# Half a product ahead of every step of a chunked scan, and its decay exponents in two fp32r products

**Profile.** One profiled execution on the slowest core, in us unless ns is written; L12 is line 12 of the kernel. 1 busy time (PEld: TensorE's weight loads), 2 busy tenths in 40 slices (PEclk: granted clock), 3 DMA queues, 4 the chain that ended last, 5 costly groups with the idle time before them and its releaser, 6 DMA issues.

```text
span 1183.9 us, 14458 instructions
## 1 busy us (share of the span) xinstructions
PE 1123.6 (95%) x5590; PEld 888.9 (75%) x5590; DVE 877.2 (74%) x1243; ACT 653.1 (55%) x875; POOL 71.3 (6%) x67
## 2 busy tenths in 40 slices
PE   5999999999999999999989999999999999999996
PEld 4889977788787676777767899667878776777765
DVE  4747796566876678998886488866659756899987
ACT  3343555555462477778443453655645516777863
POOL 3000000011200000001110000001212000000010
PEclk9999999999999999999999998999999999999998
DMA  8643343234452389997564425334336434899951
GB/s 309 211 157 108 122 165 135 79 143 143 154 194 101 132 319 357 376 365 288 164 190 159 154 86 193 121 114 143 109 106 213 153 130 164 344 362 368 370 184 71
DMA packets 79273, 229.50 MB, mean 194 GB/s; under 512 B 6304, under 2 KB 8736, under 8 KB 66912
## 3 DMA queue, kind: packets, MB, share of 16 engines
q1 hardware_dynamic: 76224, 219.90, 50.9%
q0 software_dynamic: 2688, 7.17, 2.1%
q10 hardware_dynamic: 288, 1.43, 0.3%
HBM read 227.43 MB, written 1.05 MB: 193 GB/s over the span
## 4 chain that ended last, share of the span: by engine, by line
PE 86%; ACT 5%; DVE 5%; DMA 3%; issue 1%; SPq 0%; DVEq 0%; ACTq 0%
PE bank L632 22%; PE bank L633 22%; PE bank L636 21%; PE bank L705 3%; PE bank L711 3%; PE bank L708 3%; ACT weight_hi L1210 2%; PE bank L766 2%; DVE weight_lo L1655 1%; PE bank L625 1%; PE bank L823 1%; PE bank L741 1%; PE bank L1007 1%; PE bank L946 1%; ACT L1182 1%
## 5 line engine op out<-in xcount | busy, mean ns | idle before, releaser
L1655 DVE TENSOR_TENSOR weight_lo<-ring,weight_hi 128x1024 fp32r<-128x1024 f32 x382 | 453.6, 1222 | 187.9 <-ACT weight_hi L1210 181.7
L1210 ACT ACTIVATE weight_hi<-ring 128x1024 fp32r<-128x1024 f32 x384 | 396.8, 1057 | 319.2 <-PE bank L633 218.3
L636 PE MATMUL bank<-weight_lo,hT 128*128 128x512 f32 (+1 forms) x576 | 226.7, 394 | 0.0
L632 PE MATMUL bank<-weight_hi,hT_lo 128*128 128x512 f32 x448 | 183.1, 409 | 11.8 <-DVE rt L1783 4.6
L633 PE MATMUL bank<-weight_hi,hT 128*128 128x512 f32 x448 | 179.6, 401 | 0.0
L636 PEld LDWEIGHTS bank<-weight_lo,hT 128*128 128x128 f32 x576 | 112.4, 195 | 26.0
L632 PEld LDWEIGHTS bank<-weight_hi,hT_lo 128*128 128x128 f32 x448 | 85.6, 191 | 35.8 <-issue 10.1
L632 PE MATMUL bank<-weight_hi,hS_lo 128*96 128x512 f32 x256 | 102.9, 402 | 2.7 <-DVE hS_lo L2051 2.3
L633 PE MATMUL bank<-weight_hi,hS 128*96 128x512 f32 x256 | 101.1, 395 | 0.0
L636 PE MATMUL bank<-weight_lo,hS 128*96 128x512 f32 x256 | 100.5, 393 | 0.0
L633 PEld LDWEIGHTS bank<-weight_hi,hT 128*128 128x128 f32 x448 | 85.7, 191 | 19.3
(11 more groups left out here) (287 smaller groups left out, 1872.2 us busy)
## 6 DMA issues: line engine op xcount, KB each, us to landing
ring<-in_w_in SPq DMA_DIRECT2D x68, 1024.0 KB, 7.4
ring<-in_exp_w_gate SPq DMA_DIRECT2D x32, 1024.0 KB, 4.8
ring<-in_exp_w_up SPq DMA_DIRECT2D x32, 1024.0 KB, 7.0
ring<-in_exp_w_down SPq DMA_DIRECT2D x32, 1024.0 KB, 6.2
ring<-in_w_branch SPq DMA_DIRECT2D x24, 1024.0 KB, 6.4
ring<-in_w_out SPq DMA_DIRECT2D x8, 1024.0 KB, 6.2
ring<-in_ple_w_gate SPq DMA_DIRECT2D x8, 1024.0 KB, 6.2
lnp<-in_ln_g POOLq DMA_DIRECT2D x6, 512.0 KB, 4.4
```

Source lines behind the costliest of these rows:

```text
L632: start = mm(out_, reduced(al), reduced(bh), start=first, stop=False)
L636: return start, mm(out_, reduced(ah), reduced(bl), start=False, stop=last)
L1210: nc.scalar.activation(reduced(hi), whole, ACT.Copy).then_inc(piece_rounded, 1)
L1655: V.tensor_tensor(reduced(lo), whole, hi, ALU.subtract).then_inc(remainder_ready["dve"], 1)
```

**Timings so far.**

- time, median of 3 runs: 1191.14 us
- the profiled execution's own time: 1186.01 us
- span of its trace: 1183.9 us
- TensorE matmul busy: 1123.6 us (95%)
- VectorE busy: 877.2 us (74%)
- ScalarE busy: 653.1 us (55%)
- GpSimd busy: 71.3 us (6%)
- TensorE's share of the chain that ended last: 86%
- granted clock of TensorE, mean: 0.986

**Computes.**

```python
a_cs = jnp.cumsum(dt_c * a.reshape(SSD_GROUPS, r), axis=2)
seg = a_cs[:, :, :, None] - a_cs[:, :, None]
decay = jnp.exp(jnp.where(causal[:, :, None, None], seg, -jnp.inf))
cb = jnp.einsum('bclgn,bcsgn->bclsg', cm, bm)
y_diag = jnp.einsum('bclsg,bclsgr,bcsgrp->bclgrp', cb, decay, x_dt)
...
y = y_diag + y_off + xh * d_skip
```

**Change tried.**

- Half of a product of another branch (two of its four pieces) now stands ahead of every round, where a whole one stood ahead of every second round. Rounding and remainders of the next unit follow the same halves.
- The last `y` moves behind the first piece of the next product, b_att1.
- `seg` swaps its operands. The mask `after`, copied once a layer as fp32r, is the stationary operand. The moving one is `upto` times the step decays, 512 columns for the four heads. The step decays are split in `dA_hi` and `dA_lo` on VectorE, and GpSimd writes one moving operand from each, so two fp32r matmuls of 512 columns take the place of four float32 ones of 128.
- The buffers of the new operands lie over memory that is dead by then.

```diff
-SSD_FILL = {1: ("z1", ("z", 1), 1), 3: ("g_att0", ("gate", 2), 0), 5: ("g_att1", ("gate", 3), 1),
-            7: ("b_att0", ("branch", 2), 0)}
+SSD_FILL = [("z1", ("z", 1), 1), ("g_att0", ("gate", 2), 0), ("g_att1", ("gate", 3), 1), ("b_att0", ("branch", 2), 0)]
...
# TensorE
                 for n, (g, c) in enumerate(SSD_ROUNDS):
-                    if n == 7:
+                    if n == 6:
                         pe.wait_ge(att_split, L + 1)
-                    if n in SSD_FILL:
-                        tokens(SSD_FILL[n][0], SSD_FILL[n][1], (att_hi, att_lo) if n == 7 else h2)
+                    name, unit, _ = SSD_FILL[g]
+                    tokens(name, unit, (att_hi, att_lo) if g == 3 else h2, pieces=(2 * c, 2 * c + 1))
...
-                    for r in range(SSD_R):
-                        last = mm(ps(("seg", n))[:, r * P:(r + 1) * P], segs[:, n % 2, r, :], upto,
-                                  start=True, stop=True)
-                    done(last, ("seg", n))
+                    if n == 0:
+                        pe.wait_ge(after_ready, L + 1)
+                    mm(ps(("seg", n))[:, :], reduced(after_r), reduced(segs_lo[:, n % 2, :]), start=True, stop=False)
+                    done(mm(ps(("seg", n))[:, :], reduced(after_r), reduced(segs_hi[:, n % 2, :]), start=False, stop=True),
+                         ("seg", n))
...
-                y(len(SSD_ROUNDS) - 1)
-                tokens("b_att1", ("branch", 3), (att_hi, att_lo))
+                tokens("b_att1", ("branch", 3), (att_hi, att_lo),
+                       lambda i: y(len(SSD_ROUNDS) - 1) if i == 0 else None)
...
# ScalarE
+                nc.scalar.activation(reduced(after_r), after, ACT.Copy).then_inc(after_ready, 1)
...
-                    if n in SSD_FILL:
-                        rounding(SPLIT_UNITS[SPLIT_UNITS.index(SSD_FILL[n][1]) + 1])
+                    g, c = SSD_ROUNDS[n]
+                    rounding(SPLIT_UNITS[SPLIT_UNITS.index(SSD_FILL[g][1]) + 1], (2 * c, 2 * c + 1))
...
# GpSimd
-                    nc.gpsimd.tensor_tensor(
-                        segs[:, n % 2, :, :], after.unsqueeze(1).broadcast_to([P, SSD_R, P]),
-                        dA[:, c, SSD_R * g:SSD_R * (g + 1)].unsqueeze(2).broadcast_to([P, SSD_R, P]),
-                        ALU.mult).then_inc(seg_built, 1)
+                    for dst, part in ((segs_hi, dA_hi), (segs_lo, dA_lo)):
+                        last = nc.gpsimd.tensor_tensor(
+                            reduced(dst[:, n % 2, :]).rearrange("p (r l) -> p r l", r=SSD_R),
+                            upto.unsqueeze(1).broadcast_to([P, SSD_R, P]),
+                            part[:, c, SSD_R * g:SSD_R * (g + 1)].unsqueeze(2).broadcast_to([P, SSD_R, P]), ALU.mult)
+                    last.then_inc(seg_built, 1)
...
# VectorE
-                V.tensor_tensor(dA[:, :, :], dtv[:, :, :], nega[:].unsqueeze(1).broadcast_to([P, TT, 16]),
-                                ALU.mult).then_inc(dA_ready, 1)
+                lk(V.tensor_tensor(dA[:, :, :], dtv[:, :, :], nega[:].unsqueeze(1).broadcast_to([P, TT, 16]), ALU.mult))
+                lk(V.tensor_copy(reduced(dA_hi), dA[:, :, :]))
+                V.tensor_tensor(reduced(dA_lo), dA[:, :, :], dA_hi, ALU.subtract).then_inc(dA_ready, 1)
...
-                    if n in SSD_FILL:
-                        remainders(SPLIT_UNITS[SPLIT_UNITS.index(SSD_FILL[n][1]) + 1])
+                    remainders(SPLIT_UNITS[SPLIT_UNITS.index(SSD_FILL[g][1]) + 1], (2 * c, 2 * c + 1))
```

More of the change, by code:

```diff
@@ L182, in job_table @@
     for n, (g, c) in enumerate(SSD_ROUNDS):
-        if n in SSD_FILL:
-            pair(SSD_FILL[n][0], SSD_FILL[n][2])
+        if c == 0:
+            pair(SSD_FILL[g][0], SSD_FILL[g][2])
         if c == 0:
@@ L372, in program @@
         E = p1_segs[:, 0:1024].rearrange("p (a r l) -> p a r l", a=2, r=SSD_R)
-        segs = p1_segs[:, 1024:2048].rearrange("p (a r l) -> p a r l", a=2, r=SSD_R)
+        segs_hi = uT_split[:, 1024:2048].rearrange("p (a n) -> p a n", a=2)
+        segs_lo = hS[:, :, :].rearrange("p k s -> p (k s)")[:, 2048:3072].rearrange("p (a n) -> p a n", a=2)
         prow = p1_segs[:, 0:TT * PLE].rearrange("p (t n) -> p t n", t=TT)
@@ L376, in program @@
         act_t = p1_segs[:, 0:1024].rearrange("p (a n) -> p a n", a=2)
-        pts_cb = sb("pts_cb", [2048])
+        after_all, pts_cb = sb_shared(("after_all", [2048]), ("pts_cb", [2048]))
+        after_r = after_all[:, 1664:1664 + P]
         PTs = pts_cb[:, :].rearrange("p (a b i q) -> p a b i q", a=2, b=2, i=4)
@@ L420, in program @@
         weight_s = rt[:, 23, 0, :]
+        dA_hi, dA_lo = rt[:, 21], rt[:, 22]
         sm = rt[:, 0:12].rearrange("p a t n -> p a (t n)")
@@ L471, in program @@
         seg_built = sem("seg_built")
+        after_ready = sem("after_ready")
         seg_exp = sem("seg_exp")
@@ L651, in token_piece, with tokens @@
                             done(last, (name, t))
-                def tokens(name, unit, lhs):
+                def tokens(name, unit, lhs, then=None, pieces=range(PIECES)):
                     for t in range(TT):
                         pe.wait_ge(*free((name, t), L))
-                    for i in range(PIECES):
+                    for i in pieces:
                         pe.wait_ge(*split(unit, i, L))
@@ L660, in tokens @@
                             token_piece(name, unit, t, i, lhs)
+                        if then is not None:
+                            then(i)
                 def tokens_in_turn(name, unit, lhs, operand=None, then=None):
@@ L1458, in _ @@
                         expert_rounded(e + 2)
-                        after = ("gu", e + 4) if e + 4 < NE else ("down", NE - 2)
+                        following = ("gu", e + 4) if e + 4 < NE else ("down", NE - 2)
                         for j in range(2):
-                            rounding(after, (j,))
+                            rounding(following, (j,))
                             if e % MOE_E == 2:
                                 group_rounded(e // MOE_E, j)
-                        rounding(after, (2,))
+                        rounding(following, (2,))
                         silu_gate(e + 3)
-                        rounding(after, (3,))
+                        rounding(following, (3,))
                     expert_rounded(NE - 1)
@@ L2093, in _ @@
                         expert_remainder(e + 2)
-                        after = ("gu", e + 4) if e + 4 < NE else ("down", NE - 2)
+                        following = ("gu", e + 4) if e + 4 < NE else ("down", NE - 2)
                         for j in range(2):
-                            remainders(after, (j,))
+                            remainders(following, (j,))
                             if e % MOE_E == 2:
                                 group_remainder(e // MOE_E, (j,))
-                        remainders(after, (2,))
+                        remainders(following, (2,))
                         expert(e + 3)
-                        remainders(after, (3,))
+                        remainders(following, (3,))
                     expert_remainder(NE - 1)
```

**Forecast.** TensorE was taken to bound the kernel where the change acts; 6.7 + 6.4 + 1 - 2.7 = 11.4 us less, so from 1191.1 to 1180 us, range 1175.5 to 1185 us.

**Outcome.** New time over old: 0.9936, so faster.

The kernel takes 1182.77 us (median of 7 runs, 1182.3 to 1188.51) against 1191.14 us before (7 runs, 1186.87 to 1196.42). The medians differ by 8.4 us. The ratio over the executions, which need not be that of the medians, is 0.9936, with a 95% interval of 0.9911 to 0.996, clear of 1. Of all the executions told of here, one was slow, 1201.97 us in the kernel with the order alone; it is in that kernel's median, which would be 1185.46 us without it, and not in its ratio.

What follows compares the result with a forecast made beforehand.

Steps and rivals of the forecast that it cites:

- its direction: Whole kernel: faster with chance 0.93, within 0.2% 0.04, slower 0.03.
- the bottleneck: Where the change acts, TensorE bounds the kernel, its products standing back to back.
- the shorter `seg`: Each round's `seg` on TensorE: 0.89 us becomes 0.47 us, 6.7 us less over eight rounds of two layers.
- The hidden waits: TensorE's idle 0.46 us in each group's second round and 1.82 us before the last `y` covered: 6.4 us less.
- 1 us more for refilling: TensorE after a stop: perhaps 1 us more saved, since refilling goes with the waits.
- Changes from float32 to fp32r: On TensorE, 0.19 us each, from about 5 to 12 a layer: 2.7 us added back.
- the step on the last `y`: First piece of b_att1 (2.8 us) before the last `y` should cover its 1.82 us wait; a few tenths may stay.
- its few small operations: The few small VectorE and ScalarE operations lie beside TensorE's work; no time was put for them.
- The forecast's way to slower: Doubled GpSimd work stretches VectorE's subtractions, half products get pieces late in most of 16 rounds; 1.5 us each gives about 1197 us.

Runs made afterwards that it cites:

- the order alone: Kernel before with only half products ahead of every round and the late last `y`; `seg` stays four float32 matmuls on one GpSimd operand: 1186.77 us.

**Why the prediction was right, and which step of it failed.**

The forecast was 1180 us with a range of 1175.5 to 1185, from 11.4 us less; measured are 1182.77 us and 8.4 us less. "Scan" is here TensorE's way from the first matmul on `dA` to the first transpose of yT. The time, its direction and the bottleneck held. The sum did not hold in every term, and one step was missing. That the number came out this near is partly luck: the sum left out 3.6 us of gain in the scan, and 6.6 us that a new stop took.

- **The main cause** of the gain is that half a product (5.6 us) ahead of every round hides the exponent's and VectorE's chain, and that the shorter `seg` then counts. In the scan's first layer the waits fell from 3.2 us (three of 0.46 us and one of 1.82 us) to nothing, and `seg` from 0.89 us to 0.46 or 0.55 us. The scan went from 93.0 to 87.4 us a layer in spite of a new stop of 1.9 us. Neither part does it alone: with the order alone the kernel took 1186.77 against 1189.72 us, with the fp32r `seg` alone 1201.47 us.
- **The shorter `seg` was to give 6.7 us**: from start to start its matmuls took 7.3 us in the first layer before and 4.0 us in the change, which is 6.5 us in both layers. Right in size, but only in the new order, which the prediction did not say.
- **The hidden waits were to give 6.4 us, and 1 us more for refilling**: all these waits went, and the last `y` kept none. They gave more, 9.2 us: without the new stop, the matmuls of `cb` and `y` with the idle time at them took 8.9 us from start to start in the first layer, and 13.5 us before. The 0.46 us stood in the rounds that had no product in front of them, the first ones of groups 1 to 3, not in the second ones as the prediction says.
- **Changes from float32 to fp32r were to cost 2.7 us more**: mis-sized. The products of the scan took 68.0 us in the first layer before and 68.3 us without the new stop, so 0.6 us in both layers. The 0.19 us that was read stands behind the matmul for `yoff` alone (255.72 to 256.14 us, against the usual 0.23). Behind a plain `y` the first product takes 0.32 us, not 0.23 us, and starts 0.03 us early; behind `cb` it also takes 0.32 us. In all, TensorE's way through the scan is 7.5 us shorter a layer if the new stop is taken off (93.0 to 87.4 less 1.9, 85.5 us), 15 us in both, 3.6 us more than the forecast's 11.4 us. The kernel in which the stop was taken away took 85.4 us.
- **What failed is the step on the last `y`.** The prediction follows the chain ahead of it and moves it behind the first piece of b_att1, but puts nothing for the chain that starts from it, and says of VectorE only that its few small operations lie beside TensorE's work. Between the last `y` and the first tile for the yT transposes VectorE works almost without a gap, for about 22 us, and its last part is stretched by GpSimd's sum. In the kernel before, that sum ran from 318.38 us for 4.65 us, the first multiplication by the reciprocal norm ran from 318.44 us for 5.67 us, so that its tile was ready at 324.11 us, and TensorE came at 324.36 us: 0.25 us of slack. The last `y`, moved behind a piece of 2.8 us, took that much from the cover and gave back a stop of 1.9 us in each layer. The slack could be read in the trace of before: from VectorE's line (min/median/max ns, first and last start), GpSimd's timeline, and TensorE's:

```profile
L1898 DVE TENSOR_TENSOR xtok<-xtok,gss x2: 1212/3443/5674, 318.4 to 324.0; 128x1024 f32<-128x1024 f32 x2
```

```profile
318.38 4.65 POOL L1581 TENSOR_TENSOR G<-G 128x2048 f32<-128x2048 f32 x1 [13.08 <-DVE G L1820]
```

```profile
324.36 2.04 PE L625 MATMUL bank<-cst,xtok 128*128 128x128 f32 x16
```

- **The stop cost more than its length**, since the clock fell to half for 3.4 us behind it, and the way from the yT to the mT transposes went from 34.6 to 36.0 us. Two stops of 1.9 us and twice 1.4 us are 6.6 us, and 15 - 6.6 = 8.4 us, the measured gain.
- **Shown by taking it away:** with the multiplication by the reciprocal norm put ahead of the gating that GpSimd waits for, it took 1.22 us instead of 5.62 us, TensorE's stop and the half clock went in both layers, and the kernel took 1177.08 us beside 1182.85 us for the change. How much of that is GpSimd moved away, and how much the 1.3 us of gating moved behind, was not run separately.
- **The forecast's way to slower**, GpSimd's doubled work making VectorE late, did not come in the new order, though VectorE's subtractions in the first layer's scan took 1397 ns in the mean instead of 1225 ns: TensorE waited for none of them there. It came with the fp32r `seg` alone in the old order, where `y` also waited for VectorE in the rounds without a product in front. With GpSimd's second operation left out there, the scan fell from 98.3 to 93.5 us in the first layer, though the kernel still took 1197.82 us against 1189.56 us.

**What to carry to other kernels.**

Shortening work on the busiest engine pays only where the next result is ready by then, so put the cover in first and shorten second. When an instruction is moved later to hide its wait, follow the chain that starts from it to its next meeting with the busy engine, and read the slack there: it was 0.25 us here, against a move of 2.8 us. Look also at what GpSimd runs at that moment, since putting one VectorE group ahead of GpSimd's start regained 5.8 us.

**What the runs showed of the hardware.**

- VectorE's tensor_tensor with both inputs in SBUF is held up by GpSimd's: 5.62 us instead of 1.22 us for 1024 columns under a GpSimd sum of 4.60 us, which itself took 5.50 us when it ran against three remainders. VectorE's additions of 256 columns with one input in PSUM kept their 0.41 us in every trace, also while GpSimd ran. The Trainium skill, "SBUF — State Buffer", section "Who interferes with whom", says that a VectorE instruction with two SBUF inputs contends with a GpSimd instruction that reads SBUF; the traces agree.
- A stop of about 2 us could bring half clock, but its length alone did not decide it. With stops of 1.82 us (2, kernel before) it did not come; with stops of 1.91 us it came in 5 of 6; with stops of 2.25 us at the last `y` in all of 6, for 3.4 or 6.8 us. Yet with the stops of 2.28 us that stand between products about 67 us ahead of the scan, two in each of the eight traces, it came in 1 of 16. With the fp32r `seg` alone, two stops of 0.89 and 0.55 us close together brought it too, once a layer. What decides was not tried. Of the stops of 2.28 us, TensorE's timeline in the kernel before shows one, and the window over it the full clock:

```profile
164.41 0.50 PE L632 MATMUL bank<-weight_hi,hT_lo 128*128 128x512 f32 x1 [2.28 <-DVE rt L1783]
```

```profile
162.00:172.00 10.00, 7.72 (x34) 6.13 (x34) 8.08 (x24) 7.99 (x11) 0.00 (x0) 1.00 0.57 205
```
